# Joining the residual output products of a hybrid decoder block with its expert router, tile by tile

## The diff under test

The two blocks become one. The residual units go tile by tile (both halves of a tile, then the next). The transposes of the mix stand between units of the last mixer, and the router steps of earlier tiles stand between residual units. Each tile is stored, then normed, on its own. Side buffers go from 4 to 3, and the router's constants and working tiles lie in the fourth raw weight buffer, so the first expert's fourth slice is loaded and split in the expert stage. Each norm's squares are summed in two halves.

```diff
+        ounits = []
+        for kind, half, (n0, ns, w) in outs[:4]:
+            for t in range(TT):
+                ounits.append((kind, half, t, n0))
+        N_MIX = 4 * TT
+        for t in range(TT):
+            for kind, half, (n0, ns, w) in outs[4:]:
+                ounits.append((kind, half, t, n0))
+        turns = [("mix", t) for t in range(TT)] + [("h2", t) for t in range(TT)]
+        LAST_MIX = 3 * TT
+        SIDE = 3
...
+            late = raw[slot(RING - 1)].rearrange("p k n -> p (k n)")
+            sizes = [D, TT * E, 6 * E, TOPK * E, P, E, 2 * E, 2 * E, 8, 8]
+            ends = [sum(sizes[:i + 1]) for i in range(len(sizes))]
+            g2, ex, it, eq4, tri_strict, iota_e, logits, mask, top, top_idx = (
+                late[:, b - n:b] for n, b in zip(sizes, ends))
...
+                    for m in range(RING - 1):
+                        load_expert_sub(sp, m)
+                    sp.wait_ge(s_lo, N0)
+                    sp.dma_start(wr, wrt.rearrange("(k p) n -> p k n", p=P)).then_inc(s_wr_raw, 16)
+                    sp.dma_start(g2, row(norm2_gain)).then_inc(s_c4, 16)
...
+                        sp.wait_ge(s_o3, N_MIX + 2 * t + 2)
+                        sp.dma_start(out2[t * P:(t + 1) * P, :], token_major[:, t, :]).then_inc(s_out_res, 16)
+                        sp.wait_ge(s_out_res, 16 * (t + 1))
...
+                    for k in range(KT):
+                        act.activation(T_hi[:, k, :], token_major[:, k, :], ACT.Copy).then_inc(s_T_act, 1)
+                    for k in range(4):
+                        for n in splits_after[k]:
+                            split_hi(act, n)
+                    for t in range(TT - 1):
+                        take("mix", t)
+                    for n in splits_after[4]:
+                        split_hi(act, n)
+                    for t in range(TT + 2):
+                        if t < TT:
+                            square(t, 0)
+                        if t == 0:
+                            take("mix", TT - 1)
+                            act.wait_ge(s_wr_raw, 16)
+                            act.activation(wr2[:, :, 0:E], wr, ACT.Copy).then_inc(s_wr, 1)
+                        if 2 <= t:
+                            gates_of(t - 2)
+                        if 1 <= t <= TT:
+                            take("h2", t - 1)
+                        if t < TT:
+                            square(t, 1)
+                            act.wait_ge(s_ms4, t + 1)
+                            act.activation(ss[:, 3, t:t + 1], ss[:, 2, t:t + 1], ACT.Sqrt).then_inc(s_rt4, 1)
+                        if t == TT - 1:
+                            expert_hi(act, 0)
+                    for m in range(1, LEAD - 1):
                         expert_hi(act, m)
...
+                    def norm(t):
+                        dve.wait_ge(s_ss4, 2 * t + 2)
+                        step(dve.tensor_tensor(ss[:, 4, t:t + 1], ss[:, 0, t:t + 1], ss[:, 1, t:t + 1], ALU.add))
+                        dve.tensor_scalar(ss[:, 2, t:t + 1], ss[:, 4, t:t + 1], 1.0 / D, EPS,
                                           ALU.mult, ALU.add).then_inc(s_ms4, 1)
                         dve.wait_ge(s_rt4, t + 1)
-                        step(dve.reciprocal(ss[:, 3, t:t + 1], ss[:, 2, t:t + 1]))
-                        if t == 0:
-                            dve.wait_ge(s_out_res, 16 * TT)
-                        dve.scalar_tensor_tensor(token_major[:, t, :], token_major[:, t, :], ss[:, 3, t:t + 1],
+                        step(dve.reciprocal(ss[:, 4, t:t + 1], ss[:, 3, t:t + 1]))
+                        dve.wait_ge(s_out_res, 16 * (t + 1))
+                        dve.scalar_tensor_tensor(token_major[:, t, :], token_major[:, t, :], ss[:, 4, t:t + 1],
                                                  g2[:, :], ALU.mult, ALU.mult).then_inc(s_h4, 1)
...
+                    for u in range(N_MIX):
+                        if u % TT == 2:
+                            for n in splits_after[u // TT]:
+                                split_lo(dve, n)
+                        unit(u)
+                        if u >= LAST_MIX + 2:
+                            take("mix", u - LAST_MIX - 2)
+                    take("mix", TT - 2)
+                    for n in splits_after[4]:
+                        split_lo(dve, n)
+                    dve.wait_ge(s_c4, 16 * 4)
+                    for t in range(TT + 2):
+                        if t < TT:
+                            unit(N_MIX + 2 * t)
+                        if t == 0:
+                            take("mix", TT - 1)
+                            dve.wait_ge(s_wr, 1)
+                            dve.tensor_tensor(wr2[:, :, E:2 * E], wr, wr2[:, :, 0:E].bitcast(f32),
+                                              ALU.subtract).then_inc(s_wr, 1)
+                        if t == TT + 1:
+                            expert_lo(dve, 0)
+                        if 3 <= t <= TT:
+                            slots_of_tile(t - 3)
+                        if 2 <= t:
+                            top_of_tile(t - 2)
+                        if t < TT:
+                            unit(N_MIX + 2 * t + 1)
+                        if 1 <= t <= TT:
+                            take("h2", t - 1)
+                        if t < TT:
+                            norm(t)
...
+                    for u in range(N_MIX):
+                        kind, half, t, n0 = ounits[u]
+                        if t == 0:
+                            pe.wait_ge(s_lo, n0 + 1)
+                            pe.wait_ge(s_T_dve, KT if kind == "swa" else FW // P)
+                        unit(u)
+                        if t == TT - 1:
+                            pe.wait_ge(s_mm3, u + 1)
+                            pe.sem_inc(s_used, 1)
+                        if u > LAST_MIX:
+                            pe.wait_ge(s_o3, u)
+                            transposes("mix", u - LAST_MIX - 1)
+                    for t in range(TT + 2):
+                        if t < TT:
+                            pe.wait_ge(s_T_dve, KT + job("mix", t) + 2)
+                            if t == 0:
+                                pe.wait_ge(s_lo, N0 - 2)
+                            unit(N_MIX + 2 * t)
+                        if t == 0:
+                            pe.wait_ge(s_o3, N_MIX)
+                            transposes("mix", TT - 1)
+                            pe.wait_ge(s_lo, N0)
+                        if 2 <= t:
+                            logits_of(t - 2)
+                        if 3 <= t <= TT + 1:
+                            ranks_of(t - 3)
+                        if t < TT:
+                            unit(N_MIX + 2 * t + 1)
+                            if t == TT - 1:
+                                pe.wait_ge(s_mm3, N_MIX + 2 * TT)
+                                pe.sem_inc(s_used, 4)
+                        if 1 <= t <= TT:
+                            pe.wait_ge(s_h4, t)
+                            transposes("h2", t - 1)
+                    pe.wait_ge(s_c4, 16 * 4)
...
-                    for m in range(RING, MRING):
+                    for m in range(RING - 1, MRING):
                         sp.dma_start(sub_view(mraw[m], m), expert_source(0, m)).then_inc(m_raw[m], 16)
                     n = n_items(sp)
...
                     n = n_items(act)
+                    expert_hi(act, LEAD - 1)
...
+                    expert_lo(dve, LEAD - 1)
                     dve.wait_ge(m_bias_hi, 2)
```

More of the change, by code:

```diff
@@ L1112, in _ @@
                     wide_products(len(wide) - 1)
-        s_g = [sem(f"s_g{i}") for i in range(4)]
+        s_wr_raw = sem("s_wr_raw")
+        s_g = [sem(f"s_g{i}") for i in range(3)]
         s_T = sem("s_T")
@@ L1278, in block_kernel @@
-            wr = sb(st, "wr", [P, KT, E])
+            T_hi = sb(st, "T_hi", [P, KT, T], f32r)
+            T_lo = sb(st, "T_lo", [P, KT, T], f32r)
+            side = [sb(st, f"side{i}", [P, NC]) for i in range(SIDE)]
             wr2 = sb(st, "wr2", [P, KT, 2 * E], f32r)
             br = sb(st, "br", [P, E])
-            h2T_hi = [sb(st, f"h2T_hi{i}", [P, KT, P], f32r) for i in range(2)]
-            h2T_lo = [sb(st, f"h2T_lo{i}", [P, KT, P], f32r) for i in range(2)]
-            ss = sb(st, "ss4", [P, 4, TT])
+            ss = sb(st, "ss4", [P, 5, TT])
@@ L1284, in block_kernel @@
             part = sb(st, "part", [P, E])
-            logits = sb(st, "logits", [P, TT, E])
-            top = sb(st, "top", [P, TT, 8])
-            top_idx = sb(st, "top_idx", [P, TT, 8], u32)
-            top_f = sb(st, "top_f", [P, TT, TOPK])
+            top_f = sb(st, "top_f", [P, TOPK])
             neg = sb(st, "neg", [P, TT])
-            ex = sb(st, "ex", [P, TT, E])
             gsum = sb(st, "gsum", [P, 2, TT])
-            eq4 = sb(st, "eq4", [P, TOPK, E])
-            gates = sb(st, "gates", [P, TT, E])
@@ L1294, in block_kernel @@
             away = sb(st, "away", [P, TT])
             unpicked = sb(st, "unpicked", [P, E])
```

(196 more changed lines are left out.)

56 lines of the change are left out of this document (7 added, 49 removed).

## The computation

```python
mix = sigmoid(ga) * (o_a @ w_fox_out) + sigmoid(gb) * (o_b @ w_swa_out)
hres = hres + mix @ w_out                    # 1024 tokens x 1024
h2 = rmsnorm(hres, norm2_gain)
logits = h2 @ w_router + b_router            # 32 experts
top_val, top_idx = top_k(logits, 4)
gates = softmax(top_val)
# tokens sorted by expert; each expert: clamped SwiGLU of width 1024, then
hres = hres + scatter(gates * expert(h2[tokens]))
```

## Baseline

| | |
|---|---|
| time, median of 3 | 2663.9 us (2659.57 to 2666.63) |
| the profiled execution, its time and span | 2664.78 us, 2663.0 us |
| TensorE busy | 2467.6 us (93%) |
| VectorE, ScalarE busy | 1690.4 us (63%), 1262.4 us (47%) |
| mean granted TensorE clock | 0.949 |
| one split of a 128x2048 weight slice | ScalarE 1.91 us, then VectorE 2.29 us |

### Its profile

The page is one execution under the profiler, slowest core; times in us unless marked ns, Lnnn a source line. Parts: engine busy times, 40 slices in busy tenths (PEclk is TensorE's granted clock), DMA queues, the critical chain, the costliest instruction groups (busy, mean ns, idle before and its releaser), DMA issues.

```text
span 2663.0 us, 44244 instructions
## 1 busy us (share of the span) xinstructions
PE 2467.6 (93%) x15950; PEld 1914.5 (72%) x15951; DVE 1690.4 (63%) x2207; ACT 1262.4 (47%) x1527; POOL 290.4 (11%) x181
## 2 busy tenths in 40 slices
PE   5999999799987988769999999999999999999997
PEld 4877887566665766757777777777777777777775
DVE  5341400154577431867887887779978997788776
ACT  4232311143455010536565555566656665556555
POOL 1000000000000100011111111211111111121211
PEclk9899999797999989579999999999999999999998
DMA  6122311400002413158887887789969996888768
GB/s 200 50 72 84 107 44 48 164 18 17 21 29 99 138 53 104 62 192 325 275 295 257 302 296 271 265 324 360 342 233 371 365 344 219 276 298 317 257 237 280
DMA packets 236564, 533.31 MB, mean 200 GB/s; under 512 B 15115, under 2 KB 33835, under 8 KB 236363
## 3 DMA queue, kind: packets, MB, share of 16 engines
q1 hardware_dynamic: 195328, 455.80, 47.1%
q0 software_dynamic: 18352, 57.95, 8.4%
q10 hardware_dynamic: 22811, 18.58, 2.2%
HBM read 486.71 MB, written 45.57 MB: 200 GB/s over the span
## 4 chain that ended last, share of the span: by engine, by line
PE 34%; DVE 10%; issue 7%; ACT 2%; DMA 2%; DVEq 1%; ACTq 0%; POOL 0%; POOLq 0%; SPq 0%
PE psum L258 8%; PE psum L259 8%; PE psum L260 8%; PE psum L2016 5%; DVE wlo L1879 4%; DVE mlo L1879 2%; PE psum L1970 2%; DMA raw<-w_up_dram 2%; PE psum L1993 1%; ACT mhi L1776 1%; PE psum L2000 1%; DVE gate_part L1885 1%; DVE gate_part L1890 1%; DVE up_part L1894 1%; DVEq L1636 1%
## 5 line engine op out<-in xcount | busy, mean ns | idle before, releaser
L1879 DVE TENSOR_TENSOR wlo<-raw,whi 128x2048 fp32r<-128x2048 f32 x256 | 585.2, 2286 | 120.7 <-ACT whi L1776 118.4
L1776 ACT ACTIVATE whi<-raw 128x2048 fp32r<-128x2048 f32 x256 | 487.3, 1911 | 194.8 <-DMA raw<-w_up_dram 148.4
L1879 DVE TENSOR_TENSOR mlo<-mraw,mhi 128x2048 fp32r<-128x2048 f32 x128 | 292.6, 2286 | 67.2 <-ACT mhi L1776 67.2
L258 PE MATMUL psum<-whi,xT_hi 128*128 128x512 f32 x768 | 310.9, 405 | 0.0
L260 PE MATMUL psum<-whi,xT_lo 128*128 128x512 f32 x768 | 304.8, 397 | 0.0
L259 PE MATMUL psum<-wlo,xT_hi 128*128 128x512 f32 x768 | 304.8, 397 | 0.0
L1776 ACT ACTIVATE mhi<-mraw 128x2048 fp32r<-128x2048 f32 x128 | 241.5, 1912 | 18.9 <-DMA mraw<-w_down_dram 17.9
L258 PE MATMUL psum<-whi,hT_hi 128*128 128x512 f32 (+3 forms) x600 | 237.0, 395 | 1.2 <-PE psum L260 1.2
L259 PE MATMUL psum<-wlo,hT_hi 128*128 128x512 f32 (+3 forms) x600 | 232.2, 387 | 0.0
L260 PE MATMUL psum<-whi,hT_lo 128*128 128x512 f32 (+3 forms) x600 | 232.0, 387 | 0.0
L258 PEld LDWEIGHTS psum<-whi,xT_hi 128*128 128x128 f32 x768 | 145.3, 189 | 39.0 <-issue 8.3
(11 more groups left out here) (284 smaller groups left out, 4699.1 us busy)
## 6 DMA issues: line engine op xcount, KB each, us to landing
raw<-w_up_dram SPq DMA_DIRECT2D x196, 1024.0 KB, 7.4
mraw<-w_up_dram SPq DMA_DIRECT2D x66, 1024.0 KB, 8.3
raw<-w_down_dram SPq DMA_DIRECT2D x64, 1024.0 KB, 7.7
mraw<-w_down_dram SPq DMA_DIRECT2D x64, 1024.0 KB, 6.9
raw<-w_in_dram SPq DMA_DIRECT2D x16, 1024.0 KB, 6.3
gate_d<-stage ACTq DMA_DIRECT2D x32, 256.0 KB
side<-gate_d POOLq DMA_DIRECT2D x32, 256.0 KB, 2.9
xin<-x_dram POOLq DMA_DIRECT2D x8, 512.0 KB, 4.4
```

Source lines behind the costliest of these rows:

```text
L258: pe.matmul(dst, x_hi, w_hi, start=first, stop=False)
L1776: act.activation(mhi[m % MRING][:, :, :], mraw[m % MRING][:, :, :], ACT.Copy).then_inc(m_hi, 1)
L1879: dve.tensor_tensor(mlo[m % MRING][:, :, :], mraw[m % MRING][:, :, :], mhi[m % MRING][:, :, :].bitcast(f32), ALU.subtract).then_inc(m_lo, 1)
```

## A guess before measuring

It took TensorE's work at full clock to bound the joined stretch: 90, 14, 25 and 15 us, 144 against 184, 40 gained. Less 3 to 5 us given back and 3 us of clock dips, it forecast 2630 us, between 2616 and 2648.

## Timing with the edit

Faster: a run takes 1.1% less time than it did.

The changed kernel takes 2634.2 us (median of 4 runs, 2630.4 to 2637.9) beside 2664.6 us of the kernel before: ratio 0.9888, 95% interval 0.9869 to 0.9908, or 30.4 us less. Its profiled execution spans 2632.2 us.

A forecast was written before the change was run, and what follows sets the result against it.

The forecast's parts named there:

- The main cause: From last residual eviction to last mask the router runs alone, 69 us; afterwards its work stands between products at full clock.
- TensorE's half clock: In the lone router before the change, TensorE at half clock, 43 small instructions in 9.0 us.
- The router's price inside the loop: Router steps among residual units: about 3.9 us of TensorE per tile, some 25 us falling inside the loop.
- The step that missed: 64 mix transposes, spread between products at full clock: half of 0.42 us each, 14 us on TensorE.
- The drain after the last product: Last tile's store, norm, transposes, logits and top four, covered by nothing: an estimate of 15 us.
- given back at the first expert: One expert slice loaded only in the expert stage; its split and wait precede bias splits and first tokens: 3 to 5 us.
- The 3 us for dips of the clock: TensorE's clock may dip at some breaks of the changed stretch, costing 3 us.
- residual units 90: Sixteen residual units on TensorE at full clock, 5.6 us each: 90 us.
- The way to slower: Inserted router steps hold the loop at half clock: units 10.3 us, 75 us more, about 2704 us; slower given 0.04.

## Afterwards

### Why the prediction was right, and which term of it missed

**The main cause, named rightly.** The prediction put the gain in the router: alone, after the last residual product, it cost 69 us; under the products it would cost TensorE little and leave only a drain. With only the residual units and the router joined, and the transposes of the mix back in their block, the kernel took 2630.4 us, the same as the full change at 2634.2 us (ratios of 0.9875 and 0.9888 to the kernel before, each timed beside it). In that run the way from the last residual eviction to the last tile's top-four mask fell from 69.4 to 16.5 us, and the stages ahead of it grew by 14.2 us. That is the measured outcome.

**Why the router alone was slow: half clock named, VectorE's pace shown.** The prediction set TensorE's half clock beside the router's 69 us, priced the joined steps at full clock, and did not say what paced the router alone. The clock did read 0.50 in 1060 to 1120 us before and 1.00 in the joined loop, but it is not what the router alone cost. With twelve idle wide products per tile added to the kernel before, and nothing joined, the clock read 0.94 there and the router took 69.3 us instead of 69.4 us; the kernel took 2663.6 us against 2661.2 us. With five, at a clock of 0.79, it took 67.9 us. Of the seven steps from one tile's mask to the next, six agreed within 0.05 us in all three kernels. Each tile went at the pace of VectorE, which in 45 us waited 1.7 us for TensorE, and 7.1 us of the 69.4 us passed before the first norm, until the router's constants had landed. What joining does is to put VectorE's and ScalarE's chains, the store and the wait for the constants under residual products that leave VectorE idle: it is busy 52 of 110 us in the joined loop. The full clock keeps down what TensorE must now pay inside that loop. The Trainium skill, "Perfetto Trace Analysis", section "Optimization Strategy", says that interleaving regimes whose most-contended engine differs may improve a kernel; the two stretches here are such a pair, TensorE busy 10.0 of 10 us in the one and VectorE pacing the other, and the runs agree.

**The router's price inside the loop: 25 us forecast, 18 us measured.** From the first residual product at 965.8 us to the last eviction at 1074.5 us it is 108.7 us. Sixteen units of 5.6 us (24 products 0.2335 us apart) are 89.7 us of it and the last set of mix transposes 1.0 us; 18 us are left for the router. The forecast halved the time of one narrow product at half clock, and took 0.21 us for a transpose; eight transposes took about 1.0 us in the loop, not 1.7 us.

**The step that missed: 14 us for the transposes of the mix.** The sum had TensorE's work alone, with no wait between units. On the chip the seven spread sets were 8.6 us of work and 14.7 us of waiting, and the last set 1.0 us: 24 us, no less than the separate block cost, so the gain of about 10 us that lay in this term was not there. The wait is one of program order on VectorE: the copy that frees a transpose bank stands behind the eviction of the unit in progress, so six times TensorE idles 2.4 to 2.5 us. With these two statements exchanged, and nothing else, the waits fell to 1.0 us, the way up to the last mask was 17.8 us shorter, and the kernel took 2612.2 us, where the kernel before took 2661.2 us on the same chip. The prediction checked VectorE's load and not its order.

**The drain and the handover.** The drain after the last product, an estimate of 15 us, took 15.8 us. Three to 5 us were forecast to be given back at the first expert, for the slice that is split there: 2.9 us were (from the last mask to the first expert product 39.6 against 36.7 us), and with that split moved behind the first tokens the way was 36.9 us. The 3 us for dips of the clock were 2.7 us: two tiles of the last mixer took 7.86 and 7.73 us in place of 6.46 us, where the clock read 0.84 and 0.83 over 10 us.

**The sum.** Behind the mixers' own products the forecast had 147 us up to the last mask: residual units 90, router in the loop 25, mix transposes 14, drain 15, dips of the clock 3. Measured are 150 us: 89.7, 18, 24, 15.8 and 2.7. Taken between the same instructions of the two profiles, from the first low split of the attention output on, 34.7 us are gained up to the last mask, where 37 were forecast, and 2.9 us given back behind it; the medians say 30.4 us in all. The total came out so close, 2634.2 us for 2630 us, in part by luck: the transposes cost 10 us too much and the router 7 us too little, and the two nearly cancel.

**The way to slower did not come.** A clock held at half by the inserted narrow steps would have cost 75 us (sixteen units at 10.3 us instead of 5.6 us). The clock read 1.00 over all of 965 to 1075 us, with some 28 narrow instructions between the wide ones of each tile. The Trainium skill, "TensorE: Matmul & The Clock Gate", section "Loop structure matters more than you think", has matmuls that stay back to back keep TensorE warm, and a long DMA wait between them let it go cold. In the joined loop, with TensorE busy 109.7 of 110 us, the trace agrees with the first half. In the lone router, however, TensorE was busy 9.0 of 10 us (1080 to 1090 us) with transposes and narrow products, and the clock stayed at 0.50.

### What to carry to other kernels

When one stage fills TensorE and the next fills VectorE, weave them by tile and count what the second adds to TensorE plus one drain for the last tile; that sum held here within a few microseconds. Then walk each engine's program in order: a copy that frees a buffer for TensorE must not stand behind an eviction that waits for TensorE's newest product, even when the copying engine is mostly idle. Before crediting a gain to the clock, look at who waits for whom at the low clock, and compare single runs by marks around the stage and not by their totals.

### What was not expected of the hardware

TensorE read 46.3 of 60 us busy in the lone router and its clock stood at 0.50 throughout, while in the last mixer of the changed kernel it was busy 5.8 of 10 us and the clock read 1.00. With five idle wide products per tile added to the router the granted clock of 1060 to 1120 us was 0.79, with twelve 0.94. And raising the clock from 0.50 to 0.94 over 60 us changed the kernel's time by nothing that could be measured, and the router's by 0.1 us: TensorE was not the engine that set it.
